# Eleven landing slots for weight units, and a new order at the mixer's end, in a two-layer hybrid trunk

### What is the reference?

```python
for layer in range(DEPTH):
    xn = _rms_norm(h, mix_norm_g[layer])
    za, zb, zc, zd = _split(xn @ w_in[layer], SEGMENTS)
    ya = _mixer_dilated(za, ...)
    yb = _mixer_conv(zb, ...)      # GLU, conv of width 31, LayerNorm over groups of 64, silu
    yc = _mixer_rwkv7(zc, ...)
    yd = _mixer_gla(zd, ...)
    h = h + jnp.concatenate([ya, yb, yc, yd], axis=-1) @ w_out[layer]
    hn = _rms_norm(h, ffn_norm_g[layer])
    f = _swiglu(hn, wg, wu, wd) if layer % 2 == 0 else _moe(hn, router, wg, wu, wd)
    h = h + f
```

### Which lines change?

The ring of landing slots in the feed-forward stages goes from six to eleven; the five new slots lie in `arena` below the old two and are first loaded when the first part of the output projection is done. At the mixer's end TensorE computes the convolution's mean between the first two transpositions of the attention weights and its variance after the second projection group, ahead of the attention product; VectorE and ScalarE follow that order. The low part of unit 26 moves into level 5 of the mixer, and that of unit 27 behind `transfer(2)`. Some pairs of semaphores are merged into one each, with counts to suit.

```diff
@@ -37,7 +37,8 @@
 
 UC = 1024
 RAW = 4
-RING = 6
+RING = 11
+EARLY = 6
 HELD = 6
 Z_UNITS = 24
 O_UNITS = 8
@@ -90,6 +91,8 @@
 FIRST = CON["blk"][0]
 
 NEG = -1e30
+
+EXT_COPIED = 5
 
 SET_SIGMOID, SET_SQRT, SET_LN_EXP, SET_SILU = 2, 3, 6, 18
 
@@ -324,7 +327,7 @@
             if LAYER1_AT <= n < MOE_AT:
                 return raw[:, (n - LAYER1_AT) % RAW, :]
             s = (n - (DENSE_AT if n < LAYER1_AT else MOE_AT)) % RING
-            return raw[:, s, :] if s < RAW else more_raw[:, s - RAW, :]
+            return raw[:, s, :] if s < RAW else more_raw[:, RING - 1 - s, :]
 
         def used(n):
 
@@ -474,8 +477,8 @@
             sp.dma_start(g2s[:], gla2).then_inc(sem("con2_in"), 16)
             sp.dma_start(rou[:], router).then_inc(sem("con2_in"), 16)
             o, n = CON["buckets"]
-            sp.dma_start(bkt, cons[:, o:o + n]).then_inc(sem("ext_in"), 16)
-            sp.dma_start(rel, relb).then_inc(sem("ext_in"), 16)
+            sp.dma_start(bkt, cons[:, o:o + n]).then_inc(sem("con2_in"), 16)
+            sp.dma_start(rel, relb).then_inc(sem("con2_in"), 16)
 
             def load(n, depth, source):
                 sp.wait_ge(sem("w_split"), n + 1 - depth)
@@ -499,6 +502,8 @@
                 for i in range(RING):
                     if i == RAW:
                         sp.wait_ge(sem("C_oc"), layer + 1)
+                    if i == EARLY:
+                        sp.wait_ge(sem("h_part"), 6 * layer + 1)
                     load(first + i, RAW if i < RAW else RING, first + i)
 
             mixer_units(0, RAW)
@@ -584,9 +589,9 @@
 
             def bias():
 
-                e.wait_ge(sem("ext_mm"), 1)
+                e.wait_ge(sem("ext"), 1)
                 for hh in range(4):
-                    act(ext[:, hh, :], bank[2 + hh][:, 0:3 * P], ACT.Copy).then_inc(sem("ext_sb"), 1)
+                    act(ext[:, hh, :], bank[2 + hh][:, 0:3 * P], ACT.Copy).then_inc(sem("ext"), 1)
 
             def mixers(L):
                 done = [0]
@@ -659,8 +664,8 @@
                 weigh(2)
 
                 e.wait_ge(sem("D_abs"), L + 1)
-                act(els, els, ACT.Exp).then_inc(sem("D_e"), 1)
-                e.wait_ge(sem("D_e"), L + 1)
+                act(els, els, ACT.Exp).then_inc(sem("D_ln"), 1)
+                e.wait_ge(sem("D_ln"), 2 * L + 1)
                 act(els, els, ACT.Ln, bias=1.0).then_inc(sem("D_ln"), 1)
                 z_evac(L, 16)
 
@@ -773,13 +778,13 @@
                     act(mats[:, 0:4, n, :], four(b), ACT.Copy).then_inc(sem("A_pt"), 1)
                 hi(e, unit(L, 30))
                 hi(e, unit(L, 31))
-                y_high(L, 2, "A_pv")
 
                 e.wait_ge(sem("B_var"), L + 1)
-                act(sqB, two(2), ACT.Ln, bias=C("eps", 2, 3)).then_inc(sem("B_ln"), 1)
-                e.wait_ge(sem("B_ln"), L + 1)
+                act(sqB, two(2), ACT.Ln, bias=C("eps", 2, 3)).then_inc(sem("B_rs"), 1)
+                e.wait_ge(sem("B_rs"), 2 * L + 1)
                 act(sqB, sqB, ACT.Exp, scale=-0.5).then_inc(sem("B_rs"), 1)
                 tables(SET_SILU)
+                y_high(L, 2, "A_pv")
                 e.wait_ge(sem("B_norm"), L + 1)
                 for i in range(PAIRS):
                     ins = act(yT[:, 2 + i, :], acc[:, i, :], ACT.Silu, scale=V(L, "conv_g", i),
@@ -933,7 +938,7 @@
             tables(SET_LN_EXP)
             for n in range(AHEAD, PAD):
                 hi(e, MOE_AT + n)
-            e.wait_ge(sem("R_dif"), 1)
+            e.wait_ge(sem("R_mk"), 2)
             act(dif, dif, ACT.Exp).then_inc(sem("R_exp"), 1)
             tables(SET_SILU)
             experts(0)
@@ -1045,7 +1050,7 @@
                 zs_upto(L, 2, 11)
 
                 if L == 0:
-                    e.wait_ge(sem("con2_in"), 64)
+                    e.wait_ge(sem("con2_in"), 96)
                 e.wait_ge(sem("C_lin"), 3 * (L + 1))
                 for i in range(PAIRS):
                     for q, rows in enumerate((slice(0, 32), slice(32, 64), slice(64, 128))):
@@ -1273,10 +1278,15 @@
                 project(L, 0)
                 e.wait_ge(sem("A_p"), T * L + 1)
                 turn_p(0, 0)
+                e.wait_ge(sem("B_add"), (CW + 1) * (L + 1))
+                e.wait_ge(sem("C_ln"), L + 1)
+                mm(bank[2][:, :], blk, acc, start=True, stop=True).then_inc(sem("B_mean"), 1)
                 e.wait_ge(sem("A_p"), T * (L + 1))
                 turn_p(1, 6)
                 turn_p(2, 7)
                 project(L, 1)
+                e.wait_ge(sem("B_xc"), L + 1)
+                mm(bank[2][:, :], blk, sqB, start=True, stop=True).then_inc(sem("B_var"), 1)
                 e.wait_ge(sem("A_pt"), 3 * (L + 1))
                 for i in range(PAIRS):
                     for m in range(2):
@@ -1287,22 +1297,17 @@
                         mm(o[:, P:S], vv[0], pt(4 + 2 * hh), start=False, stop=False, skip_group_check=True)
                         ins = mm(o[:, P:S], vv[1], pt(5 + 2 * hh), start=False, stop=True, skip_group_check=True)
                 ins.then_inc(sem("A_pv"), 1)
-                e.wait_ge(sem("B_add"), (CW + 1) * (L + 1))
-                e.wait_ge(sem("C_ln"), L + 1)
-                mm(bank[2][:, :], blk, acc, start=True, stop=True).then_inc(sem("B_mean"), 1)
-                e.wait_ge(sem("B_xc"), L + 1)
-                mm(bank[2][:, :], blk, sqB, start=True, stop=True).then_inc(sem("B_var"), 1)
                 project(L, 2)
                 project(L, 3)
 
             def bias():
 
-                e.wait_ge(sem("ext_in"), 32)
+                e.wait_ge(sem("con2_in"), 96)
                 for hh in range(4):
                     rows = slice(32 * hh, 32 * hh + 32)
                     ins = mm(bank[2 + hh][:, 0:3 * P], rel[rows, :], bkt[rows, :], start=True, stop=True,
                              tile_position=(32 * hh, 0))
-                ins.then_inc(sem("ext_mm"), 1)
+                ins.then_inc(sem("ext"), 1)
 
             e.wait_ge(sem("con_in"), 32)
 
@@ -1513,7 +1518,7 @@
                     e.wait_ge(sem("B_add"), (CW + 1) * L + j + 1)
                     e.tensor_tensor(acc, taps[j % 2], acc if j > 0 else bias_, ALU.add).then_inc(sem("B_add"), 1)
 
-            e.wait_ge(sem("ext_sb"), 4)
+            e.wait_ge(sem("ext"), EXT_COPIED)
             e.dma_start(ext_dram, ext).then_inc(sem("ext_out"), 16)
             e.wait_ge(sem("ext_out"), 16)
             for t, dst in ((0, bias0), (1, bias1)):
@@ -1659,7 +1664,7 @@
                            over4(C("lvl", l * P, (l + 1) * P)), ALU.mult).then_inc(sem("C_m1s"), 1)
                     if l == 0:
 
-                        e.wait_ge(sem("D_ln"), L + 1)
+                        e.wait_ge(sem("D_ln"), 2 * L + 2)
                         ch(stt(lsg, cumd, 0.0, els, ALU.min, ALU.subtract))
                         ch(e.tensor_tensor_scan(cumd, C("restart"), lsg, 0.0, ALU.mult, ALU.add))
                         c4 = cumd.rearrange("p (c s) -> p c s", s=CHUNK)
@@ -1694,7 +1699,7 @@
                                 ch(tt(cm, con_D(c), C("bd_d"), ALU.mult))
                                 stt(SD[:, c, :], SD[:, c - 1, :], eb[:, c * CHUNK + CHUNK - 1:(c + 1) * CHUNK], cm,
                                     ALU.mult, ALU.add).then_inc(sem("D_st"), 1)
-                    a, b = ((19, 19), (19, 20), (20, 21), (21, 23), (23, 24), (24, 26))[l]
+                    a, b = ((19, 19), (19, 20), (20, 21), (21, 23), (23, 24), (24, 27))[l]
                     los(L, a, b)
 
                 for n in range(2):
@@ -1722,6 +1727,7 @@
                 e.wait_ge(sem("C_g0"), L + 1)
                 next_state(0)
                 transfer(2)
+                los(L, 27, 28)
                 e.wait_ge(sem("D_rs"), L + 1)
                 ch(stt(oD, oD, V(L, "gn_g"), rsD, ALU.mult, ALU.mult))
                 e.wait_ge(sem("D_silu"), L + 1)
@@ -1774,14 +1780,13 @@
                 shares(0)
                 shares(1)
                 y_low(L, 1, "y_C")
-                los(L, 26, 28)
-                los(L, 28, 30)
-                y_low(L, 2, "A_pv")
                 e.wait_ge(sem("B_mean"), L + 1)
                 ch(tt(acc, acc, two(2), ALU.subtract))
                 tt(sqB, acc, acc, ALU.mult).then_inc(sem("B_xc"), 1)
+                los(L, 28, 30)
                 los(L, 30, 32)
-                e.wait_ge(sem("B_rs"), L + 1)
+                y_low(L, 2, "A_pv")
+                e.wait_ge(sem("B_rs"), 2 * L + 2)
                 tt(acc, acc, sqB, ALU.mult).then_inc(sem("B_norm"), 1)
                 y_low(L, 3, "y_B")
                 los(L, LAYER_UNITS, LAYER_UNITS + AHEAD)
@@ -1939,7 +1944,7 @@
                         ins = ts(dst[:, t, :], C("iota8"), idxf[:, t, q:q + 1], None, ALU.is_equal)
                 ch(ins)
                 tt(mk, e1, e2, ALU.add).then_inc(sem("R_mk"), 1)
-                tt(dif, top[:, :, 1:2], top[:, :, 0:1], ALU.subtract).then_inc(sem("R_dif"), 1)
+                tt(dif, top[:, :, 1:2], top[:, :, 0:1], ALU.subtract).then_inc(sem("R_mk"), 1)
```

### What does the profiler show before the change?

One profiled execution on the slowest core, in us unless ns is written; L12 is line 12 of the kernel. 1 busy time (PEld: TensorE's weight loads), 2 busy tenths in 40 slices (PEclk: granted clock), 3 DMA queues, 4 the chain that ended last, 5 costly groups with the idle time before them and its releaser, 6 DMA issues.

```text
span 1358.2 us, 21429 instructions
## 1 busy us (share of the span) xinstructions
PE 1317.6 (97%) x6926; PEld 1095.6 (81%) x6926; DVE 1063.9 (78%) x1281; ACT 974.1 (72%) x1377; POOL 91.9 (7%) x73
## 2 busy tenths in 40 slices
PE   7999999999999999999999999999999999999998
PEld 6998678888798977788888888778887788887886
DVE  5775765555477657898999988898988899988996
ACT  6678574444466886688877887787887788787784
POOL 0145100000001740000000000000000000000000
PEclk9999999999999999899999999999999999999999
DMA  9412265555252115599999999899999899998995
GB/s 331 139 63 79 80 216 187 187 186 184 85 184 91 63 48 170 204 357 336 338 366 381 337 356 349 294 368 369 336 356 336 305 378 353 352 356 320 360 372 196
DMA packets 97134, 351.92 MB, mean 259 GB/s; under 512 B 10928, under 2 KB 11712, under 8 KB 96896
## 3 DMA queue, kind: packets, MB, share of 16 engines
q1 hardware_dynamic: 96080, 348.23, 71.1%
q0 software_dynamic: 368, 1.57, 0.3%
q10 hardware_dynamic: 576, 0.70, 0.2%
HBM read 348.62 MB, written 1.84 MB: 258 GB/s over the span
## 4 chain that ended last, share of the span: by engine, by line
PE 85%; DVE 6%; ACT 3%; issue 3%; DMA 2%; POOL 0%; DVEq 0%; ACTq 0%; SPq 0%; POOLq 0%
PE bank L969 72%; DVE wlo L412 3%; PE bank L1322 2%; PE bank L1128 1%; PE bank L1387 1%; PE bank L1116 1%; DMA arena<-in_wst 1%; PE bank L1139 1%; ACT whi L407 1%; DMA raw<-in_wst 1%; PE bank L1408 1%; PE bank L1083 1%; PE bank L1397 0%; DMA vec<-in_vecs 0%; PE bank L1482 0%
## 5 line engine op out<-in xcount | busy, mean ns | idle before, releaser
L412 DVE TENSOR_TENSOR wlo<-raw,whi 128x1024 fp32r<-128x1024 f32 x460 | 556.4, 1231 | 76.9 <-ACT whi L407 72.6
L407 ACT ACTIVATE whi<-raw 128x1024 fp32r<-128x1024 f32 x460 | 482.2, 1056 | 113.7 <-PE bank L969 59.9
L969 PE MATMUL bank<-whi,xhi 128*128 128x512 f32 (+2 forms) x1016 | 403.8, 397 | 6.7 <-DVE wlo L412 5.3
L969 PE MATMUL bank<-whi,xlo 128*128 128x512 f32 (+2 forms) x1016 | 391.7, 386 | 0.0
L969 PE MATMUL bank<-wlo,xhi 128*128 128x512 f32 (+2 forms) x1016 | 389.8, 384 | 0.0
L412 DVE TENSOR_TENSOR wlo<-arena,whi 128x1024 fp32r<-128x1024 f32 x198 | 241.3, 1222 | 57.0 <-ACT whi L407 54.0
L407 ACT ACTIVATE whi<-arena 128x1024 fp32r<-128x1024 f32 x198 | 209.2, 1061 | 56.7 <-PE bank L969 44.1
L969 PEld LDWEIGHTS bank<-whi,xhi 128*128 128x128 f32 x1016 | 191.2, 188 | 44.3 <-issue 10.2
L969 PEld LDWEIGHTS bank<-whi,xlo 128*128 128x128 f32 x1016 | 191.1, 188 | 39.4
L969 PEld LDWEIGHTS bank<-wlo,xhi 128*128 128x128 f32 x1016 | 191.7, 189 | 36.7 <-issue 2.2
L969 PE MATMUL bank<-whi,hthi 128*128 128x512 f32 x432 | 171.9, 398 | 1.7 <-DVE htlo L1799 1.6
(11 more groups left out here) (288 smaller groups left out, 1235.8 us busy)
## 6 DMA issues: line engine op xcount, KB each, us to landing
raw<-in_wst SPq DMA_DIRECT2D x458, 512.0 KB, 5.3
arena<-in_wst SPq DMA_DIRECT2D x198, 512.0 KB, 5.2
con<-in_cons SPq DMA_DIRECT2D x1, 1414.0 KB, 11.0
h<-in_x SPq DMA_DIRECT2D x2, 512.0 KB, 4.5
lor<-in_lora SPq DMA_DIRECT2D x1, 768.0 KB, 12.4
ext_dram<-arena POOLq DMA_DIRECT2D x1, 768.0 KB, 7.4
bias<-ext_dram POOLq DMA_DIRECT2D x1, 512.0 KB, 5.8
out_h<-h SPq DMA_DIRECT2D x2, 256.0 KB, 2.6
```

The source lines that it names most:

```text
L407: e.activation(whi[:, n % HELD, used(n)], landing(n)[:, used(n)], ACT.Copy).then_inc(sem("w_high"), 1)
L412: e.tensor_tensor(wlo[:, n % HELD, used(n)], landing(n)[:, used(n)], whi[:, n % HELD, used(n)].bitcast(F32), ALU.subtract).then_inc(sem("w ...
L969: ins = mm(out_, a, b, start=start and n == 0, stop=stop_ and n == 2, skip_group_check=True)
```

### What were the times without the change?

| | |
|---|---|
| median of 3 runs | 1356.29 us (1354.78 to 1357.71) |
| profiled execution, its time and its span | 1359.96 us, 1358.2 us |
| TensorE busy | 1317.6 us, 97% of the span |
| VectorE busy | 1063.9 us, 78% |
| ScalarE busy | 974.1 us, 72% |
| HBM read | 348.62 MB, 258 GB/s with what is written |
| `raw<-in_wst` | 458 loads of 512 KB, 5.3 us to landing |
| `arena<-in_wst` | 198 loads of 512 KB, 5.2 us to landing |

### What was expected?

The prediction took TensorE to bound the kernel nearly everywhere, so only gaps could shrink. Terms of -3.8 (two layers at -1.9), -0.5 and -1.5 summed to -5.8 us, giving 1350.5 us, range 1345.5 to 1354.5.

### Did it help?

Slower: a run takes 0.65% more time than it did.

The changed kernel takes 1366.05 us (median of 6 runs, 1361.71 to 1367.33) against 1356.57 us before: a ratio of 1.0065, 95% interval 1.005 to 1.0079. It is slower by about 9 us, where the forecast was 6 us faster and its range ended at 1354.5.

A forecast was written before the change was run, and what follows sets the result against it.

The forecast's parts named there:

- what that low part costs: VectorE, ahead of the state update at 140.34: unit 27's low part adds about 1.15 us a layer.
- The new order of the mixer's end: Mixer's end: convolution's mean subtraction, square and variance matmul leave the gap before the third projection group; -3.0 us a layer.
- The gap of 3.12 us: First layer's mixer end, from attention's low half (164.43) to the third projection group (167.55); the new order removes it.
- 0.6 was put on each: Mixer's end: the inserted mean matmul and the variance matmul ahead of the attention product add about 0.6 us each.
- The term of 0.5 us for the 48 matmuls: Behind the gap: 48 matmuls took 11.94 us, twice the 24 before it 11.44; a shorter gap may return 0.5.
- The eleven slots: Experts' loop edges: more slots partly recover TensorE time lost to late weight landings at three edges; -1.5 us.
- The way to the other side that was named: Loop edges: more outstanding weight transfers delay engines' code, three edges at 4 us more, giving 1362 us; slower had 0.06.

### Why was the prediction wrong?

**The main cause is the place of one instruction.** The low part of weight unit 27 was put on VectorE behind `transfer(2)`, and from there it stands in the way of the recurrent state update that TensorE needs next. With only that low part moved one step earlier, ahead of `transfer(2)`, the changed kernel took 1356.16 us (ratio to the kernel before 1.0, 0.9987 to 1.0013) in place of 1366.05 (1.0065). With only the two low parts moved in the old kernel, it took 1362.46 us (1.0049). Ahead of `transfer(2)` VectorE waits for TensorE anyway: in the changed kernel's trace it is idle for 1.77 us and the low part takes 1.22.

**The step that failed: what that low part costs.** The prediction saw it stand ahead of the state update, and put 1.15 us a layer on it, the low part's own duration, 2.3 us for both. Its move cost 9.9 us, by the two medians above (1366.05 less 1356.16). The sum left out two things.

- *The operation behind it grew.* Pushed back by 1.2 us, VectorE's gated multiply ran beside GpSimd's next convolution add. It took 1.77 us in place of 0.74, the update began 2.2 us later, and TensorE waited 2.0 us in each layer:

```profile
PE bank L1231 <- DVE arena L1717: 2.0, 1, 2.0
...
```

  GpSimd's add lost as well:

```profile
...
138.21 2.16 POOL L1519 TENSOR_TENSOR arena<-xsq,arena 128x512 f32<-128x512 f32 x1 [1.86 <-ACT xsq L603]
...
```

  Alone such an add takes 1.27 to 1.30 us. The low part began at 138.01, GpSimd's add at 138.21 ended at 140.37, and the multiply ended only at 140.91, as if the three had taken turns. The Trainium skill, page "SBUF — State Buffer", section "Who interferes with whom", says that a VectorE instruction with two SBUF inputs contends with a GpSimd instruction that reads SBUF, that the port pair they share is an exclusive lock, and that the order of issue decides who blocks. This trace agrees with it: 1.22 us of low part, then the add, then the multiply. No run took GpSimd's add away, so the contention is read from the order in time and not shown by an experiment. The old trace had shown a sign of it one line on, a product of 1.65 us beside such an add where a product of the same shape takes about 0.7 elsewhere.

- *TensorE's clock fell behind the wait.* In the changed kernel the granted clock was 0.72 from 144 to 150 us and 0.66 from 508 to 518 us, where it was 1.00 before; 0.5 is the level of 1.2 GHz. With three unread matmuls per layer put into the wait, the clock stayed at 1.00 in both stretches, and the kernel took 1362.47 us (1.004), 3.6 us less than the changed kernel. The Trainium skill, page "TensorE: Matmul & The Clock Gate", section "What's actually happening", says that a monitor sets the array's clock to half or full by how busy TensorE has been; these rows agree. The fall is not certain: with six slots in the changed kernel, and with the two low parts moved alone, TensorE waited the same 2.0 us in each layer, and the clock fell behind it in layer 1 but stayed at 1.00 from 144 to 150 us. All six executions of the changed kernel had a mean clock of 0.982 to 0.988; with the low part one step earlier the ten lay at 0.988 to 0.993.

The profiled executions of the changed kernel and of the one with the low part earlier are 13.8 us apart, and their chains show where. The two waits are 4.0 us of it. From there to the third projection group the changed kernel takes 1.4 us more in layer 0 and 2.4 in layer 1, the falls that the added matmuls took away. The 48 matmuls of the third and fourth groups take 12.76 and 12.81 us in place of 11.17 and 11.21, and the start of layer 1, at a clock of 0.53 in place of 1.00 from 374 to 385 us, about 2.1 us. No run isolates these last two, and they differ between executions: with six slots the 48 matmuls of layer 0 took 11.17 us. Over the medians, which are 9.9 us apart, the waits and the 3.6 us are 7.6.

**The new order of the mixer's end: the right mechanism, mis-sized.** The forecast was 3.0 us a layer, from moving the convolution's mean, square and variance away from the gap ahead of the third projection group. Counted from the second state product, that group starts 25.71 us on (166.65 - 140.94) with the old order and eleven slots, and 24.74 us on with the new order and the low part out of the way: 1.0 us a layer. The missing 2.0 us come apart as follows.

- The forecast had the attention product (1.75 us on TensorE) end the gap. But ScalarE now does the variance's logarithm and exponential (0.70 and 0.63 us) and a table load (1.28 us) ahead of the copy of that product, 2.6 us in all, so the copy began at 168.03 with the product done at about 167.1. With the copy ahead of the table load the group starts 0.9 us earlier still.
- The gap of 3.12 us between the low part of the attention output and that group was read in a stretch in which the clock was down (0.86 from 160 to 172 us): the old variance matmuls took 1.74 us there, and 1.13 in layer 1 of the same trace and with eleven slots and the old order. That is 0.6 us.
- The mean and the variance matmuls take 0.86 and 0.87 us in their new places, where 0.6 was put on each: 0.5 us.

The term of 0.5 us for the 48 matmuls behind a shorter gap does not hang on the gap: they took 11.01 us with the old order and eleven slots, and 11.17 with the new one and the low part earlier.

In the medians this gain of 1.0 us a layer does not show: with the low part out of the way the changed kernel is level with the old one (an interval of 1.8 us to either side). Its mean granted clock was 0.990 against 0.992, which may hide a part; the rest is open. With the copy ahead of the table load as well, the kernel took 1351.2 us (0.9958, 0.9945 to 0.9971), which happens to be about the time that was forecast for the change as it stood.

**The eleven slots: small, and not resolved.** The forecast was 1.5 us, from waits for weights behind the loop edges of the experts. Eleven slots with the old mixer's end gave 1355.83 us (0.9988, 0.9976 to 1.0), 1.1 us with an interval of 0 to 3.3, and six slots with the new one 1365.23 against 1366.05 with eleven. The forecast of 1.5 is not refuted by this, but its ground is: the wait on which it rested (1.0 us at about 1247 us) is in the old trace only, and two other kernels with six slots did not have it.

**The way to the other side that was named did not happen.** It was later arrival of the engines' code with more transfers outstanding. From the first combine of the experts to the last the changed kernel took 685.8 us, and 686.0 with six slots. The forecast gave 0.06 to a slower kernel, and the cost that made it slower was in the sum, at 1.15 us a layer.

### What carries over to other kernels?

An instruction that is put into an engine's program is free only where that engine waits: read its timeline on both sides of the place, and move the filler across one neighbour into the wait. Price a delay by what it pushes together, not by its own length: here 1.2 us of work became a wait of 2.0 us a layer through GpSimd's add, and the clock's falls behind the two waits cost almost as much again (3.6 us). When an engine's copy is what lets TensorE start, nothing that can wait, a table load above all, should stand ahead of it. A stall that is seen once in one trace is no term for a sum.

### What did the runs show of the hardware?

- In layer 1 a wait of 2.0 us, among short matmuls, was followed by a fall of the granted clock to 1.2 GHz in all three profiled kernels that had it unfilled (0.66, 0.66 and 0.80 from 508 to 518 us); in layer 0 it was in one of the three (0.72 from 144 to 150 us, 1.00 in the others). With TensorE kept at work in the wait both stretches stayed at 1.00.
- A VectorE multiply of 128x512 took 0.74 us, and 1.77 behind a GpSimd add that was already under way; the add took 1.27 to 1.30 us alone and 2.16 beside a VectorE low part and the multiply.
- A table load of 1.28 us let the next copy start at once: the load began at 166.74, 0.02 us after the activation ahead of it, and the copy at 168.03. The Trainium skill, page "ScalarE: Activation LUTs", section "What ACT_TABLE_LOAD costs", gives about 1283 ns for the load, which agrees, and a drain of about 1380 ns besides, which this trace doesn't show.
- Eleven landing slots took 1.1 us less than six with the old order of the mixer's end, 0.8 us more with the new one. Neither is clear of the noise, and from 700 to 1300 us the DMA engines are busy for 95% of the time in both.
